# Sample attention of a decoder step: key blocks in four 32-row column tiles, gathered by 4 KB rows

**Profile.** One profiled execution on the slowest core, in us unless ns is written; L12 is line 12 of the kernel. 1 busy time (PEld: TensorE's weight loads), 2 busy tenths in 40 slices (PEclk: granted clock), 3 DMA queues, 4 the chain that ended last, 5 costly groups with the idle time before them and its releaser, 6 DMA issues.

```text
span 3001.2 us, 49623 instructions
## 1 busy us (share of the span) xinstructions
PE 2886.6 (96%) x21309; PEld 2721.2 (91%) x21309; DVE 1207.8 (40%) x1249; ACT 650.0 (22%) x1107; POOL 1052.6 (35%) x521
## 2 busy tenths in 40 slices
PE   7999999999997889999999999999999999999999
PEld 7999878876775569999999999999999999999998
DVE  5121373355452322533434334606424344444344
ACT  4100035456563222110000110311121100011103
POOL 5432100000003435443444434634454344444442
PEclk9999999989998899999999999999999999999999
DMA  5111342300103441111111111221211111111111
GB/s 178 43 51 57 113 123 73 101 2 2 72 2 127 113 134 43 50 43 49 46 45 49 42 49 46 86 80 43 86 50 43 50 49 42 49 42 49 49 42 57
DMA packets 204588, 184.95 MB, mean 62 GB/s; under 512 B 8501, under 2 KB 185906, under 8 KB 202714
## 3 DMA queue, kind: packets, MB, share of 16 engines
q1 hardware_dynamic: 193130, 159.74, 17.3%
q0 software_dynamic: 5120, 16.78, 1.9%
q10 hardware_dynamic: 6192, 6.29, 0.7%
HBM read 161.88 MB, written 25.09 MB: 62 GB/s over the span
## 4 chain that ended last, share of the span: by engine, by line
PE 80%; issue 8%; DVE 6%; POOL 2%; ACT 2%; DMA 1%; another core or an unknown queue 0%; SPq 0%; POOLq 0%; DVEq 0%; ACTq 0%
PE psum L266 48%; PE psum L476 6%; PE psum L298 5%; PE psum L1468 4%; PE psum L1874 2%; PE psum L286 2%; DVE xlo L338 2%; PE psum L1848 1%; POOL whl L237 1%; PE psum L2326 1%; PE psum L2310 1%; PE psum L1452 1%; PE psum L1811 1%; POOL whl L240 1%; DVE nmax L1977 1%
## 5 line engine op out<-in xcount | busy, mean ns | idle before, releaser
L266 PE MATMUL psum<-xhi,whl 128*128 128x344 f32 x4704 | 873.8, 320 | 1.7 <-ACT vCs L676 0.6
L237 POOL TENSOR_TENSOR whl<-wraw,zeroc 128x1024 fp32r<-128x1024 f32 x186 | 373.1, 2006 | 1169.1 <-PE psum L266 824.3
L266 PEld LDWEIGHTS psum<-xhi,whl 128*128 128x128 f32 x4704 | 764.8, 188 | 2.6 <-issue 1.7
L240 POOL TENSOR_TENSOR whl<-wraw,whl 128x1024 fp32r<-128x1024 f32 x186 | 501.6, 2697 | 14.6
L266 PE MATMUL psum<-xlo,whl 128*128 128x344 f32 x2352 | 499.5, 321 | 0.0
L266 PE MATMUL psum<-ahi,whl 128*128 128x344 f32 x2304 | 427.4, 319 | 0.2
L266 PEld LDWEIGHTS psum<-xlo,whl 128*128 128x128 f32 x2352 | 398.4, 189 | 0.0
L266 PEld LDWEIGHTS psum<-ahi,whl 128*128 128x128 f32 x2304 | 373.1, 188 | 4.4 <-DVE ftmp L542 3.7
L532 DVE CAST ahi<-frel 128x1032 fp32r<-128x1032 f32 x64 | 171.2, 2675 | 475.5 <-ACT frel L522 475.1
L520 ACT ACTIVATE frel<-psum 128x1032 f32<-128x1032 f32 x64 | 66.2, 1034 | 1231.6 <-PE psum L266 1190.0
L542 DVE TENSOR_TENSOR ftmp<-psum,fscale 128x1032 f32<-128x1032 f32 x128 | 157.5, 1231 | 310.8 <-PE psum L266 250.4
(11 more groups left out here) (415 smaller groups left out, 3214.2 us busy)
## 6 DMA issues: line engine op xcount, KB each, us to landing
wraw<-in_w_ffn SPq DMA_DIRECT2D x128, 512.0 KB, 3.8
rows<-in_cache_cmp_kv SPq DMA_DIRECT2D x128, 128.0 KB, 2.5
wraw<-in_w_in_ab SPq DMA_DIRECT2D x26, 512.0 KB, 3.8
hT<-h_spill SPq DMA_DIRECT2D x8, 1032.0 KB, 8.2
wraw<-in_w_in_c SPq DMA_DIRECT2D x16, 512.0 KB, 3.9
h_spill<-hT SPq DMA_DIRECT2D x4, 1032.0 KB, 7.8
h_spill<-hT SPq DMA_DIRECT2D x1, 4128.0 KB, 13.1
wrow<-in_state_win_kv SPq DMA_DIRECT2D x4, 1024.0 KB, 5.9
```

The lines of the kernel that those rows point to most:

```text
L237: pool.tensor_tensor(whl[:, s, 0, :], raw, zeroc[:, 0:1].to_broadcast([P, UNIT]), ALU.add).then_inc(w_hi, 1)
L240: pool.tensor_tensor(whl[:, s, 1, :], raw, whl[:, s, 0, :].bitcast(F32), ALU.subtract).then_inc(w_ready, 1)
L266: last = pe.matmul(psum[:, 3 * bset + c, 0:TC], w, rhs[ah][:, k0 + k, c * TC:(c + 1) * TC], start=(k == 0 and n == 0), stop=(k == kn - 1 a ...
```

**Old kernel.**

- median of 3 runs: 3017.82 us (3012.4 to 3018.95)
- the profiled execution: time, span: 3002.93 us, 3001.2 us
- TensorE busy: 2886.6 us (96%)
- VectorE, ScalarE, GpSimd busy: 40%, 22%, 35%
- prompt attention's last products: end at about 933 us
- sample attention: about 934 to 1100 us
- indirect gathers: 64, issued from 934.3 to 1059.0 us

**Computes.**

```python
def masked_softmax(s, mask):
    s = jnp.where(mask, s.astype(jnp.float32), -jnp.inf)
    m = jnp.max(s, axis=-1, keepdims=True)
    ...
    e = jnp.exp(s - m)
    return e / jnp.maximum(jnp.sum(e, axis=-1, keepdims=True), 1e-30)
...
def ab_sample(h, page_table, cache_cmp, cache_sel, win_buf, s_hgrn, ...):
    za, q, kv_cmp, kv_sel, kv_win, gates = split_ab(h @ w_in)
    ...
    full_sel = jnp.concatenate([gather_pages(cache_sel, page_table), kv_sel], axis=1)
    o_cmp, o_sel = nsa_cmp_sel(q, full_cmp, full_sel, q_pos, pe, w1, w2)
    kv_w = jnp.concatenate([win_buf, kv_win], axis=1)
    o_win = window_attn_dense(q, kv_w, q_pos, k_pos)
    out = merge_ab(o_a, o_cmp, o_sel, o_win, gates, w_out, h.dtype)
    return out, kv_cmp, kv_sel, kv_w[:, T:], s_new
```

**Modification.** A gathered row is now 4 KB (four keys with their values), so a sample takes 4 transfers instead of 8, and each partition holds four keys of four pages. The 2,048 keys of a sample form four blocks of 512. Each block is scored against only the 32 query columns of the sample's half (4 samples x 8 heads), and its result goes to its own 32 partitions of one PSUM bank: four products into four column tiles. Mask, maximum, exponential and transposes then work on 128 x 512 instead of 64 x 2,048; each block keeps its own maximum and sum, and a last stage joins the blocks and the new key by their maxima. The value products go to the same four column tiles and add up over the samples of a half in PSUM. The window branch is built the same way, four samples in four tiles, with the new row written into the place of the row that drops out. The gathers of the first three samples and the window rows of the later ones start at other points of the prompt's attention, and the output projection's weights load after another step.

```diff
+        def gather(pool, table, dst, b, sem_):
+            view = table.rearrange("n (m e) a g d -> (n m) (e a g d)", e=4)
+            for i in range(4):
+                pool.indirect_dma_start(out=dst[:, i, :], out_offset=None, in_=view,
+                                        in_offset=bass.IndirectOffsetOnAxis(ap=idx[:, b * 4 + i:b * 4 + i + 1], axis=0))\
...
+            def window_rows(x):
+                by_row = state_win[0, 2 * x:2 * x + 2].rearrange("b (i p) a g d -> p b i (a g d)", p=P)
+                sp.dma_start(wrow[x][1:P, :, :, :], by_row[1:P, :, :, :]).then_inc(s_wr[x], 16)
+                for y in range(2):
+                    sp.dma_start(wrow[x][0:1, y, 1:4, :], by_row[0:1, y, 1:4, :]).then_inc(s_wr[x], 16)
+                sp.dma_start(wrow[x][0:1, :, 0, :], kvs[SEQ + 2 * x:SEQ + 2 * x + 2, 512:768].unsqueeze(0))\
+                    .then_inc(s_wr[x], 16)
...
-            for x in range(4):
-                if x == 1:
...
-                    sp.wait_ge(p_cb, GROUPS)
...
+            window_rows(0)
...
+            sp.wait_ge(p_qk, len(SOFT))
+            window_rows(1)
+            window_rows(2)
+            sp.wait_ge(p_pv, len(SOFT))
+            window_rows(3)
...
-                if b == 0:
-                    pool.wait_ge(p_cb, GROUPS)
-                if b == 3:
-                    pool.wait_ge(sP, PE_S["pnw"])
...
+            pool.wait_ge(p_qk, soft_no[job_no[("c", NT - 1, 0)]] + 1)
+            gather(pool, cache_sel[0], srows[0], 0, s_sr[0])
+            pool.wait_ge(p_qk, len(SOFT))
+            gather(pool, cache_sel[0], srows[1], 1, s_sr[1])
+            pool.wait_ge(p_pv, len(SOFT))
+            gather(pool, cache_sel[0], srows[2], 2, s_sr[2])
...
+            pool.wait_ge(sP, PE_S["wv1"])
+            gather(pool, cache_sel[0], srows[3], 3, s_sr[3])
+            for b in range(4, NB):
+                pool.wait_ge(sP, PE_S[f"V{b - 4}"])
+                gather(pool, cache_sel[0], srows[b % 4], b, s_sr[b % 4])
...
+            def selected_scores(b):
...
+                for i in range(4):
+                    last = pe.matmul(psum[32 * i:32 * i + 32, b % 2, :], qm[:, b, 32 * half:32 * half + 32],
+                                     ktb[b % 2][:, i, :], start=True, stop=True)
...
+            def probs_back(b):
...
+                for e in range(4):
+                    last = pe.transpose(psum[:, 2, e * P:(e + 1) * P], sc[:, b % 2, e * P:(e + 1) * P], ident[:, :])
...
+            def selected_values(b):
...
+                for e in range(4):
+                    for i in range(4):
+                        last = pe.matmul(psum[32 * i:32 * i + 32, bank, 0:P], pts[:, b % 4, e, 32 * i:32 * i + 32],
+                                         srows[b % 4][:, i, 256 * e + P:256 * e + 2 * P],
+                                         start=(b % 4 == 0 and e == 0), stop=(b % 4 == 3 and e == 3),
+                                         skip_group_check=True)
...
+            for b in range(1, NB):
                 for i in range(4):
...
+                    keys_back(b, i)
+                probs_back(b - 1)
+                selected_scores(b)
+                selected_values(b - 1)
...
-            sp.wait_ge(sP, PE_S["v4"])
+            sp.wait_ge(sP, PE_S["V5"])
```

More of the change, by code:

```diff
@@ L1086, in dve_index @@
             dve.wait_ge(m_io, 1)
[L1087 to L1091, removed]
+            v = pt[:, :].rearrange("p (n q) -> p n q", q=4)
+            for q in range(4):
+                r = slice(32 * q, 32 * q + 32)
+                dve.tensor_scalar(idx[r, :], v[r, :, q], 32.0, iotm[r, :], ALU.mult, ALU.add).then_inc(m_ix, 1)
         def dve_iota(dve):
             dve.wait_ge(m_io, 1)
-            link("dve", dve.tensor_copy(iotm[0:64, :], iot[0:64, :]))
-            s, v = link("dve", dve.tensor_scalar(iotm[64:P, :], iot[64:P, :], -64.0, None, ALU.add))
+            for q in range(4):
+                s, v = link("dve", dve.tensor_scalar(iotm[32 * q:32 * q + 32, :], iot[32 * q:32 * q + 32, :], -32.0 * q,
+                                                     None, ALU.add))
             dve.wait_ge(s, v)
@@ L2058, in build @@
         R = NB * HB
-        NK = 16 * P
         wrow = [at(f"wrow{x}", R_G + 8192 * (x - 1) if x else R_W + 8192, [P, 2, 4, 256]) for x in range(4)]
[L2061 to L2067, removed]
+        srows = [at(f"srows{x}", off, [P, 4, 1024]) for x, off in
+                 enumerate((R_G + 49664, R_W + 16384, R_G + 33280, R_G + 8256))]
+        ktb = [at("ktb0", R_W, [P, 4, 512]), at("ktb1", R_G + 24832, [P, 4, 512])]
+        sc = at("sc", R_H, [P, 2, 512])
         qe = at("qe", R_H + 4096, [R, 16, 64])
+        wsc = at("wsc", R_H + 4096, [P, 2, 512])
+        rowd = at("rowd", R_H + 4096, [2, 5, 32])
+        rown = at("rown", R_H + 4736, [2, 5, 32])
+        rows1 = at("rows1", R_H + 5376, [2, 3, 32])
         qm = at("qm", R_H + 8192, [P, NB, R])
         qs = at("qs", R_H + 10240, [NB, 512])
+        osel = at("osel", R_H + 10240, [P, 2, P])
+        owin = at("owin", R_H + 11264, [P, 2, P])
         qrow = at("qrow", R_H + 15360, [R, 64])
+        knz = at("knz", R_H + 15360, [P, NB, 3])
+        g2 = at("g2", R_H + 15456, [R, 2])
+        half8 = at("half8", R_H + 15488, [2, NB])
         g64 = at("g64", R_H + 15616, [R, 3])
@@ L2100, in steps @@
             return {n: i + 1 for i, n in enumerate(names)}
-        groups = [f"{b}_{g}" for b in range(NB) for g in range(4)]
         def pe_selected():
[L2105 to L2111, removed]
@@ L2113, in act_selected @@
-        def act_selected():
[L2114 to L2122, removed]
-        def dve_selected():
[L2125 to L2138, removed]
+            order = ["K0_0", "K0_1", "wpt0", "K0_2", "wpt1", "K0_3", "wv0", "wv1", "S0"]
@@ new lines, in pe_selected @@
+            for b in range(1, NB):
+                order += [f"K{b}_{i}" for i in range(4)] + [f"PT{b - 1}", f"S{b}", f"V{b - 1}"]
+                order += ["base"] if b == 2 else []
+            return order + ["PT7", "ST", "V7"]
+        def act_selected():
+            order = ["k0_0", "k0_1", "wx1", "k0_2", "k0_3"]
+            for b in range(1, NB):
+                order += [f"k{b}_0", f"k{b}_1", f"ex{b - 1}", f"k{b}_2", f"k{b}_3"]
+            return order + ["ex7"]
+        def dve_selected():
+            order = ["ma0", "mx0"]
+            for b in range(1, NB):
+                order += [f"pts{b - 1}", f"ma{b}", f"mx{b}"]
+                order += ["osel0"] if b == 5 else []
+            return order + ["st", "pts7"]
@@ L2172, in pool_sample @@
                                pattern=[[4, 16]], channel_multiplier=-1).then_inc(s_m16, 1)
-            for b in range(NB):
-                if b == 0:
-                    pool.wait_ge(p_cb, GROUPS)
-                if b == 3:
-                    pool.wait_ge(sP, PE_S["pnw"])
-                if b >= 4:
-                    pool.wait_ge(sP, PE_S[f"v{b - 4}"])
-                gather(pool, cache_sel[0], srows[b % 4], b, range(NT), s_sr[b % 4])
+            pool.wait_ge(m_ix, 4)
+            pool.wait_ge(p_ql, 2 * NT)
+            pool.wait_ge(p_qk, soft_no[job_no[("c", NT - 1, 0)]] + 1)
[4 more added lines that the diff above has]
+            gather(pool, cache_sel[0], srows[2], 2, s_sr[2])
+            pool.wait_ge(p_cb, GROUPS)
+            pool.wait_ge(p_ea, banks_done(WORK[-1]))
+            pool.memset(pts[:, :, :, :], 0.0).then_inc(s_m16, 1)
+            pool.wait_ge(sP, PE_S["wv1"])
[3 more added lines that the diff above has]
+                gather(pool, cache_sel[0], srows[b % 4], b, s_sr[b % 4])
         def pe_sample_step(pe, x, bank):
@@ L2187, in pe_sample_step @@
                 pe.wait_ge(m_kn, 16)
-                for y in range(2):
-                    last = pe.transpose(psum[:, bank, y * NB:(y + 1) * NB], kvnew[:, 256 + 256 * y:384 + 256 * y],
-                                        ident[0:NB, 0:NB])
+                last = pe.transpose(psum[:, bank, 0:NB], kvnew[:, 256:384], ident[0:NB, 0:NB])
             elif x == 2:
@@ new lines, in pe_sample, with done, window_keys, window_scores @@
+        def pe_sample(pe):
+            def done(last):
+                last.then_inc(sP, 1)
+            def window_keys(b):
+                pe.wait_ge(s_wr[b // 2], 64)
+                if b >= 2:
+                    pe.wait_ge(sA, ACT_S[f"wk{b - 2}"])
+                for i in range(4):
+                    last = pe.transpose(psum[:, 4 + b % 2, i * P:(i + 1) * P], wrow[b // 2][:, b % 2, i, 0:P], ident[:, :])
+                done(last)
+            def window_scores(half):
+                pe.wait_ge(sA, ACT_S[f"wk{4 * half + 3}"])
+                for j in range(4):
+                    last = pe.matmul(psum[32 * j:32 * j + 32, half, :], qm[:, 4 * half + j, 32 * half:32 * half + 32],
+                                     ktb[half][:, j, :], start=True, stop=True)
+                done(last)
+            def window_probs_back(half):
```

(293 more changed lines are left out.)

207 lines of the change are left out of this document (78 added, 129 removed).

**Forecast.** Gathers were to bound the selected branch; gathers and window rows run until about 990 us, then 12 us gaps, 16 us ending and 4 us clock start the output projection at about 1,022 us, giving 2,940 us (range 2,915 to 2,970).

**After the run.** New time over old: 1.0116, so slower.

| | before | after |
|---|---|---|
| median | 3011.12 us (10 runs, 3000.94 to 3025.22) | 3046.28 us (10 runs, 3040.48 to 3049.32) |
| ratio, after to before | | 1.0116, 95% interval 1.0096 to 1.0136 |
| profiled execution: time, span | 3002.93 us, 3001.2 us | 3043.92 us, 3042.2 us |
| TensorE busy | 2886.6 us (96%) | 2817.0 us (93%) |
| first product of the output projection | 1100.04 us | 1138.47 us |

The kernel became 1.2% slower, although TensorE has 70 us less to do. From the output projection on both traces take the same time within 3 us (1901.2 and 1903.7 us). The loss lies in the stage that was rebuilt.

A forecast was written before the change was run, and what follows sets the result against it.

The forecast's parts named there:

- 3 MB of window rows: Before the selected branch: window rows, starting only at about 928 us, take 11 us at 286 GB/s.
- The forecast's own way to a slower kernel: Selected branch: tiles run serially, gather waits halve the clock, 20 us a sample, 3,037 us in all; slower had chance 0.05.
- about 1,022 us: Start of the output projection, forecast at about 1,022 us instead of 1,100, 78 us earlier.
- the gathers and the gaps between them: Selected branch: gathers become the limit, 57 us or 7.1 us a sample, with 12 us of gaps between refills.
- 10 us each: Selected branch: in four column tiles scores fall from 36.1 and values from 32.1 us to 10 us each, some 48 us less.
- The transposes of the keys: TensorE in the selected branch: the key transposes stay, at 21.3 us.
- the forecast's own figure for TensorE's work alone: Selected branch: TensorE would need some 6 us a sample, less than the gathers' 7.1 us.
- The 12 us of gaps set aside for refills: Selected branch: gaps between gather refills add 12 us before the output projection.
- The last sample and the joining stage: End of the selected branch: the last sample and a longer joining stage take 16 us before the output projection.

**Why the prediction was wrong.**

The forecast was 2,940 us, with a range from 2,915 to 2,970 us, against the 3,018 us that the kernel before had in its first three runs (3,011 us in all ten). Measured were 3046.28 us.

**The main cause.** The change writes the new row into partition 0 of the window buffer, and so it moves the old rows of partitions 1 to 127 in a transfer of their own. That transfer ran at 24 GB/s with a DMA share of 0.07, about one engine of sixteen, where the transfers of 128 partitions in the kernel before, together with the gathers, ran at 377 GB/s with all sixteen. The three that start late landed 43.1 us apart, TensorE waited 123.5 us for them (4.2 us in the kernel before), and the rest of the stage stood behind that wait. With that transfer cut into 112 and 15 partitions, and nothing else changed, the kernel took 2932.26 us, 0.9746 of the kernel before (0.9717 to 0.9774); with the kernel before's transfer cut into 127 partitions and 1, and nothing else changed, it took 3126.88 us, 1.0405 of it (1.0372 to 1.0437). With the transfer cut into 126 and 1 the kernel after took 2928.6 us, so the one partition left over is not what costs. By the Trainium skill's page DMA: Bandwidth & Descriptors, section Why a DMA increments its semaphore by 16 and not by 1, a transfer uses the largest number of engines up to 16 that divides its slowest dimension (longer than 1) on both sides, so 127 partitions get one; the share of 0.07 here agrees.

**The step that failed.** The sum gave 3 MB of window rows 11 us, at the 286 GB/s of the kernel before. That rate was measured where transfers of 128 partitions and gathers ran; the forecast carried it over to transfers of 127 without a look at their shape. The three transfers landed 43.1 us apart instead, and TensorE's wait for them grew from 4.2 to 123.5 us. The forecast's own way to a slower kernel, tiles one after another and a clock at half speed, was another mechanism and did not occur: the tiles overlapped, and in the stretch of the selected branch the clock was 0.96 of full speed.

**What held, on the path.** With the transfer cut, the output projection started at 1024.58 us (1100.04 before); forecast was about 1,022 us. That the two lie so close is in part luck: the forecast had the gathers and the gaps between them set the pace, and measured was another path (next paragraph). Four tiles run side by side: at full clock, one untiled score product of 512 columns took 1.07 us, and four of them in four tiles took 1.07 us. Scores took 8.5 us and values 9.3 us, where 10 us each was forecast, from 36.1 and 32.1 us. By the Trainium skill's page TensorEngine Tiling (Array Packing), section Overview, a dimension of at most 32 allows up to four times the speed; the products at full clock agree, with 4 times for the scores and 3.5 times for the values (32 records in 1.06 us, untiled in 3.66 us). The sum of the scores fell by a little more, as part of the untiled ones ran at half clock (two records in 1.97 us). The transposes of the keys stayed, 21.3 and 20.7 us. How the gain divides between the tiles and the earlier start of gathers and window rows was not run apart.

**What was mis-sized without cost.** The gathers were to set the pace at 7.1 us a sample. In the kernel with the cut at 112, the scores of the eight samples start from 968.07 to 1008.87 us, 5.8 us apart on average, which is the forecast's own figure for TensorE's work alone (some 6 us). No wait of the key transposes is put down to a gather: the first three samples' rows are there when the branch starts (a DMA share of 0.03 from 955 to 960 us), and at 258 GB/s the others keep up. The 12 us of gaps set aside for refills were not seen. The last sample and the joining stage, forecast at 16 us, took 13.8 us, from 1010.8 us, where the values of the seventh sample end, to 1024.58 us.

**What the clock added.** While TensorE waited in the slow kernel the granted clock was 0.50 of full speed, the lower of its two levels (1.2 and 2.4 GHz), and the first products behind each wait ran at it: eight transposes in 1.97 us against 1.09 us later. That is some microseconds beside 123.5.

**What to carry to other kernels.**

When a transfer is cut to leave a row out, look at the partition count that remains: 127 took 43 us for 1 MB, while 128, 126 and 1, or 112 and 15 did not hold the kernel up. In this profile it showed as a DMA share near 1/16 at a low, constant rate with all compute engines nearly idle. Both names that the profile gave, the small transfer that landed last and the small transfer whose issue took long, stood behind the slow one, so follow the chain back to the large transfer issued just before them. Before a measured rate is carried over to a new transfer, check that the transfer still has the shape that the rate was measured on.

**What the runs showed of the hardware.**

The slow transfers also held the queue that issued them: SyncE issued each in 0.25 to 0.42 us, but its next instruction, a transfer of 3 KB, lasted 50.70 us behind the first late one and 41.4 us behind each of the next two, so the three ran one behind the other. In the kernel before, issuing its last three took 2.51 us together. An instruction was held behind spread transfers as well, but for less: the last set's second transfer took 11.29 us to issue where the cut was 112 and 15, and 8.58 us where it was 126 and 1. And f32 products into four 32-row column tiles ran side by side in this kernel: four score products took the 1.07 us of one untiled, and 32 value products' records took 1.06 us, where the same number untiled took 3.66 us.
